# Turning of the input and the first norm of an encoder trunk, made one stage in three token groups

## The chip, the cores and the metric

The kernel runs on one core of a Trainium2 chip. The metric is the device time of one execution in microseconds (us), from the first to the last instruction and what the runtime puts around them; the median of the runs counts. The profile is of one execution of its own.

## The reference, cut to what matters

The kernel computes a trunk of two layers (neighbourhood attention, then RWKV-7 mixing, each followed by a gated MLP) on 1280 tokens of 1024 channels: 1024 tokens of a prompt and 256 of a sample. Everything is 32-bit. What the change touches is the very start, the norm in front of the attention's products:

```python
def _rms(x, g):
    xf = x.astype(jnp.float32)
    y = xf * lax.rsqrt(jnp.mean(xf * xf, axis=-1, keepdims=True) + RMS_EPS)
    return (y * g.astype(jnp.float32)).astype(x.dtype)
...
def neighbourhood_attention(h, w_qkv, w_o, q_gain, k_gain, rpb):
    qkv = (h @ w_qkv).reshape(b, rows, GRID_W, 3, N_HEADS, HEAD_DIM)
...
        hn = _rms(x, norm_mix[i])
            x = x + neighbourhood_attention(hn, ...)
```

The unnormed x is wanted again later, as the residual.

## The kernel before, in words

The kernel works with channels on the 128 partitions: x is held as 8 channel tiles (KT) of 128 channels by 1280 tokens (T), so that weights and activations meet in TensorE without a further turn. It is a chain of phases. Each allocates its tiles and semaphores, gives each engine a program of its own, and at its end clears its semaphores and waits at a barrier of all engines (`Phase.__exit__`, L50 to L55). So no instruction of a phase begins before the one in front of it has ended on every engine. Within a phase the order on an engine is written out by hand, and semaphores tie the engines together. Two phases concern us, and the first part of a third.

`transpose_in` (phase tin, L104 to L152) turns x. For each of ten blocks of 128 tokens SyncE loads 128 rows of 1024 channels (L121, 512 KB), TensorE turns them by eight transposes of 128 by 128 into PSUM (L132), VectorE copies the 1024 columns to SBUF (L143), and ScalarE issues the write to `xres` in DRAM (L150), which has runs of 512 bytes. Rows, PSUM and columns have two buffers each. SyncE loads block b once block b - 2 is turned; VectorE copies block b once the write of block b - 2 has landed.

`rms_norm` (phase an, L209 to L291) is called with `tile_order=True` inside `attention_inputs` (L1045), which owns its outputs `hh` and `hl`. SyncE loads the constant `ones`, then x back from `xres` in eight channel tiles (L227, 640 KB each), then the gain vector (L229). ScalarE squares a channel tile (L237), TensorE adds the squares over all channels by products with a matrix of ones (L256, in three token groups of 512, 512 and 256), with one semaphore for ones and gain (`small_in`, 32) in front of the first. After the eighth tile VectorE forms mean plus epsilon for each group (L264), ScalarE takes the root of all 1280 (L239), VectorE inverts them (L268). Then, for each channel tile k, VectorE multiplies x by gain and inverse root into `h` (L278, two buffers), ScalarE rounds the product to the high part `hh` (L245), and GpSimd subtracts to get the low part `hl` (L288). High and low parts are what the three-term products of the next phase multiply. They are written in an order of tiles that the attention wants: `tiled` and `by_tile` (L301 to L312) permute the tokens of the prompt (8 columns of a 64-wide grid together) and of the sample (32 columns), so L245 and L288 are two instructions a tile, of 1024 and 256 columns.

`qkv_products` (phase qkv, L592) follows. It loads a few constants (from L620 on) and the first weights, splits them on ScalarE (L732) and GpSimd (L660), and starts its products at L698. It has its own loads and starts all of them after the barrier.

```python
TOK_GROUPS = ((0, 512), (512, 512), (1024, 256))
CREDIT = 2
```

Later lines that serve as prices: L461 and L1191 spread roots over 128 by 128 by real 32-bit products (two records each, as at L256); L2289 and L2263 are a product of three operands on VectorE and the subtraction on GpSimd, of 512 and 256 columns, in the phase `rwkv_gate`.

## Time and profile before

| | |
|---|---|
| median of 3 runs | 4756.24 us (4748.13 to 4765.1) |
| the profiled execution | 4757.24 us |
| its span | 4755.3 us |
| mean granted TensorE clock | 0.947 of 2.4 GHz |
| TensorE busy (products) | 4244.9 us, 89% |
| VectorE busy | 1979.3 us, 42% |
| ScalarE busy | 1367.2 us, 29% |
| GpSimd busy | 1287.1 us, 27% |
| mean DMA rate | 78 GB/s |

The shares are means over phases with different limits. PE is TensorE, PEld its weight loads, DVE VectorE, ACT ScalarE, POOL GpSimd and SP SyncE; a q behind the name is the engine's instruction queue, where DMAs are issued. Names of tiles begin with the phase: `tin_`, `an_`, `al_`, `qkv_`. In a row of a timeline the first number is the start from the beginning of the span and the second the length, and the bracket tells for how long the engine had been idle and what ended that. An `xN` merges N instructions.

### The profile page before, as it was taken

What the parts mean: (1) busy time and instruction counts of PE and PEld (TensorE: products, weight loads), DVE (VectorE), ACT (ScalarE), POOL (GpSimd) and SP (SyncE); (2) the same over time, 40 slices, a digit from 0 to 9 for tenths busy, and PEclk for the clock granted to TensorE, in tenths of its full rate; (3) what the DMA queues carried; (4) which work ended last, traced back from release to release, by engine and by line L of the source; (5) the groups of instructions that cost most, each with busy time, mean ns of one, the idle gap of its engine ahead of it and who ended that gap; (6) DMA issues with size and microseconds to landing.
All of it is one profiled execution on the core that took longest, in us unless ns stands there. A gap on an engine that the chain in (4) does not pass through costs nothing. (4 is left out here: it accounts for less than half of the span.)

```text
span 4755.3 us, 111044 instructions
## 1 busy us (share of the span) xinstructions
PE 4244.9 (89%) x49032; PEld 3569.4 (75%) x49032; DVE 1979.3 (42%) x3539; ACT 1367.2 (29%) x2860; POOL 1287.1 (27%) x874
## 2 busy tenths in 40 slices
PE   3899988999999999797977888888878999999997
PEld 2688955888888887675756777777755888888886
DVE  3011045245153351325317778878733253252441
ACT  1111156211011111235414555555532211111110
POOL 1211033311111113411106656656612311111110
PEclk6899989999999999899978999999988999999998
DMA  4111242411312213121232222222132312313215
GB/s 133 57 57 60 71 126 81 124 42 37 128 40 72 89 39 107 55 75 47 83 96 66 76 76 76 76 75 77 54 123 80 113 36 63 103 40 102 62 50 165
DMA packets 402635, 372.31 MB, mean 78 GB/s; under 512 B 63056, under 2 KB 370512, under 8 KB 399984
## 3 DMA queue, kind: packets, MB, share of 16 engines
q1 hardware_dynamic: 390320, 354.75, 24.3%
q10 hardware_dynamic: 11840, 10.49, 0.6%
q8 instruction: 388, 6.36, 0.6%
q14 instruction: 87, 0.71, 0.1%
HBM read 257.68 MB, written 107.48 MB: 77 GB/s over the span
## 5 line engine op out<-in xcount | busy, mean ns | idle before, releaser
L422 POOL TENSOR_TENSOR f_wlow<-f_raw,f_whigh 128x1024 fp32r<-128x1024 f32 (+1 forms) x152 | 360.2, 2370 | 1670.8 <-ACT f_whigh L493 1670.8
L478 PE MATMUL f_ps<-fx_hh,f_whigh 128*128 128x512 f32 (+1 forms) x2112 | 529.9, 359 | 0.0
L478 PE MATMUL f_ps<-fx_hl,f_whigh 128*128 128x512 f32 (+1 forms) x2112 | 528.9, 358 | 0.0
L478 PE MATMUL f_ps<-fx_hh,f_wlow 128*128 128x512 f32 (+1 forms) x2112 | 528.5, 358 | 0.0
L493 ACT ACTIVATE f_whigh<-f_raw 128x1024 fp32r<-128x1024 f32 (+1 forms) x152 | 156.6, 1030 | 924.0 <-PE f_ps L478 895.2
L478 PEld LDWEIGHTS f_ps<-fx_hl,f_whigh 128*128 128x128 f32 x2112 | 349.0, 189 | 65.7
L478 PEld LDWEIGHTS f_ps<-fx_hh,f_wlow 128*128 128x128 f32 x2112 | 348.9, 189 | 65.3
L478 PEld LDWEIGHTS f_ps<-fx_hh,f_whigh 128*128 128x128 f32 x2112 | 349.1, 189 | 64.8
L478 PE MATMUL f_ps<-mo_oh,f_whigh 128*128 128x512 f32 (+1 forms) x1440 | 361.1, 359 | 25.7 <-POOL f_wlow L422 25.7
L478 PE MATMUL f_ps<-mo_ol,f_whigh 128*128 128x512 f32 (+1 forms) x1440 | 360.4, 359 | 0.0
L478 PE MATMUL f_ps<-mo_oh,f_wlow 128*128 128x512 f32 (+1 forms) x1440 | 360.0, 358 | 0.0
L547 DVE TENSOR_TENSOR f_xo<-f_ps,f_xo 128x512 f32<-128x512 f32 x168 | 90.8, 596 | 619.1 <-PE f_ps L478 587.0
L1610 PE MATMUL sc_inv_ps<-sc_tf,sc_bl 64*64 64x64 f32 x6400 | 297.8, 227 | 38.2 <-issue 25.3
L2091 POOL TENSOR_TENSOR sc_bl<-sc_bm,sc_m_level 128x512 f32<-128x512 f32 (+1 forms) x160 | 245.7, 1558 | 228.8 <-DVE sc_pc L1914 228.8
L478 PEld LDWEIGHTS f_ps<-mo_oh,f_whigh 128*128 128x128 f32 x1440 | 240.5, 189 | 69.0 <-POOL f_wlow L422 26.3
L1610 PEld LDWEIGHTS sc_inv_ps<-sc_tf,sc_bl 64*64 64x64 f32 x6400 | 245.8, 136 | 60.1 <-issue 56.1
L478 PEld LDWEIGHTS f_ps<-mo_ol,f_whigh 128*128 128x128 f32 x1440 | 240.1, 188 | 43.0
L478 PEld LDWEIGHTS f_ps<-mo_oh,f_wlow 128*128 128x128 f32 x1440 | 240.1, 188 | 42.8
L1206 PE MATMUL ri_ps<-ri_xh,ri_whigh 128*128 128x512 f32 (+1 forms) x672 | 184.3, 385 | 76.9 <-DVE ri_xl L1322 75.2
L1621 PE MATMUL sc_inv_ps<-sc_pt,sc_rf 64*64 64x64 f32 x5120 | 230.0, 225 | 17.9 <-issue 17.7
L1621 PEld LDWEIGHTS sc_inv_ps<-sc_pt,sc_rf 64*64 64x64 f32 x5120 | 190.7, 136 | 19.2 <-issue 19.0
L568 DVE TENSOR_TENSOR f_gp<-f_ps,f_rs 128x1024 f32<-128x1024 f32 x44 | 54.0, 1226 | 356.7 <-PE f_ps L478 327.0
(267 smaller groups left out, 8458.0 us busy)
## 6 DMA issues: line engine op xcount, KB each, us to landing
f_xo<-xres SPq DMA_DIRECT2D x64, 640.0 KB
xres<-f_xo SPq DMA_DIRECT2D x56, 640.0 KB, 2.9
f_raw<-in_ffn_w_gate SPq DMA_DIRECT2D x44, 512.0 KB
f_raw<-in_ffn_w_up SPq DMA_DIRECT2D x44, 512.0 KB
sc_rk<-rkvl SPq DMA_DIRECT2D x80, 256.0 KB
rkvl<-ri_ot SPq DMA_DIRECT2D x28, 640.0 KB, 2.9
f_raw<-in_ffn_w_down SPq DMA_DIRECT2D x32, 448.0 KB
qkv_raw<-in_na_w_qkv SPq DMA_DIRECT2D x24, 512.0 KB, 5.5
```

The lines of the kernel that those rows point to most:

```text
L422: nc.gpsimd.tensor_tensor(wlow[:, m % 2, 0:kt], raw[:, 0:kt], whigh[:, m % 2, 0:kt].bitcast(F32), ALU.subtract).then_inc(cut_lo, 1)
L478: last = nc.tensor.matmul(ps[:, m % 2, n, 0:count], w[:, m % 2, k], x[:, k, t0:t0 + count], start=(k == 0 and w is whigh and x is xh), sto ...
L493: nc.scalar.activation(whigh[:, m % 2, 0:kt], raw[:, 0:kt], ACT.Copy).then_inc(cut_hi, 1)
L547: last = nc.vector.tensor_tensor(dst, src, old, ALU.add)
L568: nc.vector.tensor_tensor(gp[:, 1:1025], flat(s), rs[:, 0:1024], ALU.mult)
L1206: last = nc.tensor.matmul(ps[:, m % 2, q, 0:count], w[:, m % 2, k], src[:, k, t0:t0 + count], start=(k == 0 and w is whigh and src is xh), ...
L1610: return nc.tensor.matmul(p_ps[z][side(h, z), s * C:(s + 1) * C], bl[rows, G % 2, z, k, s], tf[rows, G % 2, z, s], start=True, stop=True)
L1621: return nc.tensor.matmul(t_ps[z][halves[h], s * C:(s + 1) * C], rf[rows, G % 3, z, s], pt[rows, z, s], start=True, stop=True)
L2091: nc.gpsimd.tensor_tensor(bl[:, G % 2, z, k:k + ks], src, mask, ALU.mult).then_inc(done[z], 1)
```

## The change

`transpose_in` and `rms_norm` go, and `turned_norm` takes the place of both, as the phase an inside `attention_inputs`. It keeps the turned x in SBUF (`xt`) and reads nothing back. The rows of all ten blocks have buffers of their own, and SyncE issues their loads one after the other. Squares and sums are made by token block of 128 instead of by channel tile: ScalarE squares 8 by 128 columns, and TensorE makes eight products of 128 columns a block, after the turn of the next block. Mean, root, inverse, product, high and low part are made for each of three token groups (blocks 0 to 3, 4 to 7, 8 and 9), group 0 between the copies of later blocks. `h` has four buffers of 512 columns. The write of a block to `xres` is issued by ScalarE right behind the block's square, and ScalarE waits for all ten at the end of the phase. The permuted order of the outputs is the same. What is computed is the same.

In the diff a line that is only "..." marks what is left out.

```diff
-def transpose_in(nc, x, xres, consts):
...
+def turned_norm(nc, x, xres, gain, consts, out_hi, out_lo):
+
+    NX = T // P
+    first_of = (0, 4, 8)
+    last_of = (3, 7, 9)
+
+    def group_of(b):
+        return min(b // 4, 2)
+
+    def parts(t, gi):
+        if gi == 2:
+            return t[:, T_PROMPT:T].rearrange("p (j r c) -> p j r c", j=T_SAMPLE // P, c=SC2)
+        rows = t[:, 0:T_PROMPT].rearrange("p (j r c) -> p j r c", j=T_PROMPT // P, c=TC)
+        return rows[:, :, 8 * gi:8 * gi + 8, :]
+
+    def by_rows(t, gi):
+        if gi == 2:
+            return t[:, 0:T_SAMPLE].rearrange("p (r j c) -> p j r c", j=T_SAMPLE // P, c=SC2)
+        return t.rearrange("p (r j c) -> p j r c", j=T_PROMPT // P, c=TC)
+
+    with Phase(nc, "an") as ph:
+        xt = ph.sb("xt", [P, KT, T])
+        rows = ph.sb("rows", [P, NX, D])
+        sq = ph.sb("sq", [P, 2, KT, P])
+        rs = ph.sb("rs", [P, T])
+        h = ph.sb("h", [P, 4, 512])
+        g = ph.sb("g", [P, KT])
         ident = ph.sb("ident", [P, P])
+        ones = ph.sb("ones", [P, P])
+        turn_ps = ph.ps("turn_ps", [P, 2, KT, P])
+        sum_ps = ph.ps("sum_ps", [P, 3, 512])
+        ident_in, ones_in, gain_in, stored = (ph.sem(n) for n in ("ident_in", "ones_in", "gain_in", "stored"))
+        rows_in = ph.sems("rows_in", NX)
+        turned, copied, squared, summed = (ph.sem(n) for n in ("turned", "copied", "squared", "summed"))
+        averaged, rooted, inverted = (ph.sem(n) for n in ("averaged", "rooted", "inverted"))
+        h_done, hi_done, lo_done = (ph.sem(n) for n in ("h_done", "hi_done", "lo_done"))
         with nc.Block() as block:
             @block.sync
             def _(sp):
                 sp.dma_start(ident[:], consts["ident"]).then_inc(ident_in, 16)
+                for b in range(NX):
+                    sp.dma_start(rows[:, b], x[b * P:(b + 1) * P, :]).then_inc(rows_in[b], 16)
+                    if b == 1:
+                        sp.dma_start(ones[:], consts["ones"]).then_inc(ones_in, 16)
+                with nc.allow_non_contiguous_dma("gain by channel"):
+                    sp.dma_start(g[:], gain.rearrange("(k p) -> p k", p=P)).then_inc(gain_in, 16)
             @block.tensor
             def _(pe):
+                def turn(b):
+                    pe.wait_ge(rows_in[b], 16)
+                    if b >= 2:
+                        pe.wait_ge(copied, b - 1)
+                    for k in range(KT):
+                        last = nc.tensor.transpose(turn_ps[:, b % 2, k], rows[:, b, k * P:(k + 1) * P], ident[:])
+                    last.then_inc(turned, 1)
+
+                def sum_squares(b):
+                    pe.wait_ge(squared, b + 1)
+                    gi = group_of(b)
+                    at = (b - first_of[gi]) * P
+                    for k in range(KT):
+                        last = nc.tensor.matmul(sum_ps[:, gi, at:at + P], ones[:], sq[:, b % 2, k], start=(k == 0), stop=(k == KT - 1))
+                    last.then_inc(summed, 1)
+
                 pe.wait_ge(ident_in, 16)
+                turn(0)
+                pe.wait_ge(ones_in, 16)
+                for b in range(1, NX):
+                    turn(b)
+                    sum_squares(b - 1)
+                sum_squares(NX - 1)
             @block.vector
             def _(dve):
+                def copy_out(b):
+                    dve.wait_ge(turned, b + 1)
+                    nc.vector.tensor_copy(xt[:, :, b * P:(b + 1) * P], turn_ps[:, b % 2]).then_inc(copied, 1)
+
+                def average(gi):
+                    t0, n = TOK_GROUPS[gi]
+                    dve.wait_ge(summed, last_of[gi] + 1)
+                    nc.vector.tensor_scalar(rs[:, t0:t0 + n], sum_ps[:, gi, 0:n], 1.0 / D, RMS_EPS, ALU.mult, ALU.add).then_inc(averaged, 1)
+
+                def invert(gi):
+                    t0, n = TOK_GROUPS[gi]
+                    dve.wait_ge(rooted, gi + 1)
+                    nc.vector.reciprocal(rs[:, t0:t0 + n], rs[:, t0:t0 + n]).then_inc(inverted, 1)
+                    dve.wait_ge(inverted, gi + 1)
+                    dve.wait_ge(copied, last_of[gi] + 1)
+
+                def scale(gi, k):
+                    t0, n = TOK_GROUPS[gi]
+                    m = gi * KT + k
+                    if m >= 4:
+                        dve.wait_ge(lo_done, m - 3)
+                    nc.vector.scalar_tensor_tensor(h[:, m % 4, 0:n], xt[:, k, t0:t0 + n], g[:, k:k + 1], rs[:, t0:t0 + n],
+                                                   ALU.mult, ALU.mult).then_inc(h_done, 1)
+
+                for b in range(NX):
+                    copy_out(b)
+                    if b == 4:
+                        average(0)
+                    if b == 5:
+                        invert(0)
+                        dve.wait_ge(gain_in, 16)
+                    if 5 <= b < 9:
+                        scale(0, 2 * (b - 5))
+                        scale(0, 2 * (b - 5) + 1)
+                    if b == 8:
+                        average(1)
+                invert(1)
+                for k in range(KT):
+                    scale(1, k)
+                    if k == 3:
+                        average(2)
+                invert(2)
+                for k in range(KT):
+                    scale(2, k)
             @block.scalar
             def _(act):
+                def square(b):
+                    act.wait_ge(copied, b + 1)
+                    if b >= 2:
+                        act.wait_ge(summed, b - 1)
+                    nc.scalar.activation(sq[:, b % 2], xt[:, :, b * P:(b + 1) * P], ACT.Square).then_inc(squared, 1)
+                    act.dma_start(xres[:, :, b * P:(b + 1) * P], xt[:, :, b * P:(b + 1) * P]).then_inc(stored, 16)
+
+                def root(gi):
+                    t0, n = TOK_GROUPS[gi]
+                    act.wait_ge(averaged, gi + 1)
+                    nc.scalar.activation(rs[:, t0:t0 + n], rs[:, t0:t0 + n], ACT.Sqrt).then_inc(rooted, 1)
+
+                def high(gi, k):
+                    m = gi * KT + k
+                    act.wait_ge(h_done, m + 1)
+                    nc.scalar.activation(parts(out_hi[:, k], gi), by_rows(h[:, m % 4], gi), ACT.Copy).then_inc(hi_done, 1)
+
+                for b in range(NX):
+                    square(b)
+                    if b == 4:
+                        root(0)
+                    if 5 <= b < 9:
+                        high(0, 2 * (b - 5))
+                        high(0, 2 * (b - 5) + 1)
+                    if b == 8:
+                        root(1)
+                for k in range(KT):
+                    high(1, k)
+                    if k == 3:
+                        root(2)
+                for k in range(KT):
+                    high(2, k)
+                act.wait_ge(stored, 16 * NX)
+
+            @block.gpsimd
+            def _(pool):
+                def low(gi, k):
+                    m = gi * KT + k
+                    pool.wait_ge(hi_done, m + 1)
+                    nc.gpsimd.tensor_tensor(parts(out_lo[:, k], gi), by_rows(h[:, m % 4], gi), parts(out_hi[:, k].bitcast(F32), gi),
+                                            ALU.subtract).then_inc(lo_done, 1)
+
+                for gi in range(3):
+                    for k in range(KT):
+                        low(gi, k)
...
-def rms_norm(nc, name, xres, gain, consts, out_hi, out_lo, tile_order=False):
...
-def tiled(t):
...
-def attention_inputs(nc, xres, gain, w_qkv, q_gain, k_gain, qkn, vtok, consts):
+def attention_inputs(nc, x, xres, gain, w_qkv, q_gain, k_gain, qkn, vtok, consts):
     with Phase(nc, "al") as ph:
...
-        rms_norm(nc, "an", xres, gain, consts, hh, hl, True)
+        turned_norm(nc, x, xres, gain, consts, hh, hl)
...
-    transpose_in(nc, a["x"], xres, consts)
-    attention_inputs(nc, xres, a["norm_mix"][0], a["na_w_qkv"][0], a["na_q_gain"][0], a["na_k_gain"][0], qkn, vtok, consts)
+    attention_inputs(nc, a["x"], xres, a["norm_mix"][0], a["na_w_qkv"][0], a["na_q_gain"][0], a["na_k_gain"][0], qkn, vtok, consts)
```

## Rows read from the trace of the kernel before

**Rows 1.** The page: the span of the profiled execution, core 0

```profile
span 4755.3 us, 111044 instructions
```

**Rows 2.** Busy time by stretch: start:end, length, busy of PE, PEld, DVE, ACT, POOL, clock, DMA

```profile
0.00:43.82 43.82, 18.51 (x80) 15.11 (x80) 12.25 (x10) 0.00 (x0) 0.20 (x4) 0.64 0.81 241
43.82:59.93 16.11, 0.00 (x0) 0.00 (x0) 0.00 (x0) 3.82 (x3) 0.00 (x0) 0.50 0.89 330
59.93:79.25 19.32, 19.28 (x48) 9.76 (x48) 0.00 (x0) 8.90 (x7) 0.00 (x0) 0.90 0.00 0
79.25:90.40 11.15, 0.00 (x0) 0.00 (x0) 9.78 (x5) 1.27 (x1) 0.00 (x0) 0.72 0.00 0
90.40:125.43 35.03, 0.00 (x0) 0.00 (x0) 18.45 (x8) 10.90 (x16) 29.33 (x16) 0.50 0.00 0
125.43:142.20 16.77, 0.00 (x1) 0.03 (x1) 0.15 (x1) 3.82 (x2) 4.65 (x2) 0.50 0.52 133
```

**Rows 3.** Timeline of the turning, 0 to 43.8 us: start, length, engine, line

```profile
5.34 3.67 PE L132 MATMUL tin_ps<-tin_ident,tin_rows 128*128 128x128 f32 x16 [5.34 <-DMA tin_rows<-in_x]
7.43 1.23 DVE L143 COPY tin_cols<-tin_ps 128x1024 f32<-128x1024 f32 x1 [7.43 <-PE tin_ps L132]
...
11.25 1.09 PE L132 MATMUL tin_ps<-tin_ident,tin_rows 128*128 128x128 f32 x8 [2.24 <-DMA tin_rows<-in_x]
...
15.08 1.96 PE L132 MATMUL tin_ps<-tin_ident,tin_rows 128*128 128x128 f32 x8 [2.74 <-DMA tin_rows<-in_x]
```

**Rows 4.** Timeline of the norm and of what follows it

```profile
76.30 1.28 ACT L239 ACT_TABLE_LOAD   x1
...
82.21 8.15 DVE L268 RECIPROCAL an_rs<-an_rs 128x1280 f32<-128x1280 f32 x1 [1.33 <-ACT an_rs L239]
...
96.48 3.59 DVE L278 SCALAR_TENSOR_TENSOR an_h<-an_xt,an_g,an_rs 128x1280 f32<-128x1280 f32 x1 [3.06 <-POOL al_hl L288]
...
105.15 3.60 DVE L278 SCALAR_TENSOR_TENSOR an_h<-an_xt,an_g,an_rs 128x1280 f32<-128x1280 f32 x1 [2.91 <-POOL al_hl L288]
...
126.23 0.34 SPq L620 DMA_DIRECT2D qkv_ident<-in_c_ident  x1
```

**Rows 5.** Groups by line and form, 0 to 130 us: busy, mean ns of one

```profile
L288 POOL TENSOR_TENSOR al_hl<-an_h,al_hh 128x1024 fp32r<-128x1024 f32 x8 | 20.3, 2536 | 95.6 <-ACT al_hh L245 95.6
...
L237 ACT ACTIVATE an_sq<-an_xt 128x1280 f32<-128x1280 f32 x8 | 10.2, 1270 | 21.0 <-PE an_ps L256 17.5 <-DMA an_xt<-xres 3.5
...
L288 POOL TENSOR_TENSOR al_hl<-an_h,al_hh 128x256 fp32r<-128x256 f32 x8 | 9.5, 1188 | 0.0
L245 ACT ACTIVATE al_hh<-an_h 128x1024 fp32r<-128x1024 f32 x8 | 8.5, 1057 | 27.9 <-DVE an_h L278 27.8
...
L245 ACT ACTIVATE al_hh<-an_h 128x256 fp32r<-128x256 f32 x8 | 3.2, 400 | 0.0
L264 DVE TENSOR_SCALAR an_rs<-an_ps 128x512 f32<-128x512 f32 x2 | 1.3, 684 | 40.0 <-PE an_ps L256 40.0
```

**Rows 6.** Sources L2289 and L2263, in a later stage: ns minimum/median/maximum

```profile
L2289 DVE SCALAR_TENSOR_TENSOR rg_t<-rg_bt,rg_prm,rg_t x24: 484/750/753, 3527.7 to 3641.1; 128x512 f32<-128x512 f32 x16, 128x256 f32<-128x256 f32 x8
...
L2263 POOL TENSOR_TENSOR mo_ol<-rg_t,mo_oh x24: 723/1270/1300, 3531.2 to 3642.7; 128x512 fp32r<-128x512 f32 x16, 128x256 fp32r<-128x256 f32 x8
```

**Rows 7.** Timeline of later stages: real 32-bit products of 128 columns

```profile
968.77 1.05 PE L461 MATMUL f_extra<-f_ident,f_rc 128*128 128x128 f32 x8
...
1899.45 4.38 PE L1191 MATMUL ri_ps<-ri_ident,ri_rc 128*128 128x128 f32 x20 [0.75 <-DVE ri_rc L1296]
```

**Rows 8.** Busy time by stretch, as rows 2, for the granted clock (after POOL)

```profile
10.00:15.00 5.00, 1.09 (x8) 0.86 (x8) 0.27 (x1) 0.00 (x0) 0.00 (x0) 0.74 0.88 250
...
65.00:80.00 15.00, 14.21 (x41) 7.28 (x39) 0.75 (x2) 8.18 (x7) 0.00 (x0) 1.00 0.00 0
```

**Rows 9.** Source L150 (ns of one issue) and tile an_xt (its eight loads)

```profile
L150 ACTq DMA_DIRECT2D xres<-tin_cols x10: 548/549/682, 8.8 to 39.4; - x10
...
DMA to landing us min/median/max: 4.1/7.2/10.3
```

More of the change, by code:

```diff
@@ L116, in _ @@
                 sp.dma_start(ident[:], consts["ident"]).then_inc(ident_in, 16)
-                sp.sem_inc(turned, CREDIT)
-                with sp.Fori(0, T // P // 2) as j:
-                    for s in range(2):
-                        sp.wait_ge(turned, j * 2 + (s + 1))
-                        sp.dma_start(rows[:, s, :], x[bass.ds(j * 2 * P + s * P, P), :]).then_inc(rows_in[s], 16)
+                for b in range(NX):
+                    sp.dma_start(rows[:, b], x[b * P:(b + 1) * P, :]).then_inc(rows_in[b], 16)
+                    if b == 1:
+                        sp.dma_start(ones[:], consts["ones"]).then_inc(ones_in, 16)
@@ L123, in _ @@
+                with nc.allow_non_contiguous_dma("gain by channel"):
+                    sp.dma_start(g[:], gain.rearrange("(k p) -> p k", p=P)).then_inc(gain_in, 16)
             @block.tensor
             def _(pe):
-                pe.wait_ge(ident_in, 16)
-                pe.sem_inc(copied, CREDIT)
-                with pe.Fori(0, T // P // 2) as j:
-                    for s in range(2):
-                        pe.wait_ge(rows_in[s], j * 16 + 16)
-                        pe.wait_ge(copied, j * 2 + (s + 1))
-                        for k in range(KT):
-                            last = nc.tensor.transpose(ps[:, s, k, :], rows[:, s, k * P:(k + 1) * P], ident[:])
-                        last.then_inc(turned, 1)
+                def turn(b):
[5 more added lines that the diff above has]
+                    last.then_inc(turned, 1)
@@ L135, in _ @@
+                for b in range(1, NX):
+                    turn(b)
+                    sum_squares(b - 1)
+                sum_squares(NX - 1)
             @block.vector
             def _(dve):
-                for s in range(2):
-                    dve.sem_inc(stored[s], 16)
-                with dve.Fori(0, T // P // 2) as j:
-                    for s in range(2):
-                        dve.wait_ge(turned, j * 2 + (s + 1 + CREDIT))
-                        dve.wait_ge(stored[s], j * 16 + 16)
-                        nc.vector.tensor_copy(cols[:, s], ps[:, s]).then_inc(copied, 1)
+                def copy_out(b):
+                    dve.wait_ge(turned, b + 1)
+                    nc.vector.tensor_copy(xt[:, :, b * P:(b + 1) * P], turn_ps[:, b % 2]).then_inc(copied, 1)
@@ L145, in _ @@
+                invert(1)
[6 more added lines that the diff above has]
+                    scale(2, k)
             @block.scalar
             def _(act):
-                with act.Fori(0, T // P // 2) as j:
-                    for s in range(2):
-                        act.wait_ge(copied, j * 2 + (s + 1 + CREDIT))
-                        act.dma_start(xres[:, :, bass.ds(j * 2 * P + s * P, P)], cols[:, s]).then_inc(stored[s], 16)
```

88 lines of the change are left out of this document (removed).

## The prediction

> **What bounds it now.** The span [rows 1] is 4755.3 us and the profiled execution took 4757.2 us; the median of the three runs is 4756.2, so sums against this execution can stand for the median, and I give them as they come out. About 0.3% (14.3 us) is what a measurement of this kernel can tell from no change.
>
> I read first the busy time by stretch [rows 2]. Only one phase runs at a time, since each ends in a barrier of all engines, so what the first 125.43 us cost is paid in full, and what follows begins 0.8 us after them with SyncE's first load of the product phase [rows 4]. Five stretches make them up. The turning lasts 43.82 us, with TensorE busy for 18.5 and VectorE for 12.3. Then 16.11 us go to reading x back, with no TensorE at all. The sums of squares take 19.32 us, TensorE full. Mean, root and inverse take 11.15 us, nearly all of it VectorE. The scaling and splitting take 35.03 us, with GpSimd busy for 29.3. No two of them overlap. Then the timelines [rows 3, 4] give the order inside, and the groups by form [rows 5] the price of one instruction.
>
> **The last stretch.** VectorE's product of 1280 columns takes 3.59 us where GpSimd is busy beside it, and the next such one starts 8.67 us later [rows 4], two channel tiles on: 4.34 us a tile. In a later stage the same kinds take 0.750 us (VectorE, 512 columns), 0.484 (256), 1.270 (GpSimd, 512) and 0.723 (256) [rows 6]; that is 1.04 and 2.14 ns a column. By these a tile needs 3.09 us of GpSimd (1024 and 256 columns), which leaves 1.25 of VectorE's 1.55 us that is not covered. So the two take turns rather than run together. Scaled to one instruction each, a pair of 512 columns costs 1.27 + (0.75 - 0.30) = 1.72, with a hand-over 1.75 us, and one of 256 columns 0.93.
>
> **What goes.** The read-back (16.11 us) and its wait for the gain vector go altogether. The writes of x stay, ten of them, but no later work waits for one, apart from ScalarE's last wait. The rest is moved so that it can overlap.
>
> **The new stage, step by step.** Its clock starts with the kernel. SyncE issues all loads at once. The first block lands as now, and TensorE starts at 5.34 [rows 3]. The eight loads of the read-back landed 4.1 to 10.3 us after issue [rows 9], and that stretch moved 330 GB/s [rows 2]: a block of 524 kB each 1.6 us, so the tenth is there at about 20 us, well before its turn. The gain's load is behind them and is wanted after 27 us: nothing.
>
> TensorE per block: eight transposes at 1.09 us (clock up) or 1.96 (down) [rows 3], then eight products of 128 columns, two records each. Eight such records took 1.05 us in one place, 20 took 4.38 in another [rows 7], so sixteen cost about 1.9 or 3.5 us. A block costs 3.0 us at 2.4 GHz and 5.5 at 1.2. The first two blocks are turned as now in 3.67 us, to 9.0. Block 0 is copied by 8.66 (7.43 + 1.23), its square (1.27 us for 1280 columns, less 256 at 0.86 ns, the slope of L245: 1.05) is there at 9.8, and its sum ends at about 12.0. From a block's turn to its square 2.6 us pass, and TensorE has 3.0 us of other work meanwhile, so it does not wait. Three more blocks: the fourth sum ends at 21.0.
>
> Then the first group's chain. The mean is 0.68 us [rows 5] on VectorE, to 21.8. ScalarE is later: block 4 is turned at 19.1, copied at 20.5, squared at 21.6; the write's issue takes 0.55 [rows 9], the table load 1.28 [rows 4], the root 0.62 (the 1057 ns of 1024 columns less 512 at 0.86), so 24.2. **This is the one issue that stands on the path.** The inverse is 8.15 us for 1280 columns, so 3.26 for 512: 27.6. One product (0.75) and ScalarE's high part (0.62) later, with hand-overs, GpSimd starts at 29.2.
>
> From 27.6 to the end of group 0, VectorE has eight products and the copies of blocks 6 to 8 (3 x 1.23). With nothing beside it this is 9.7 us, to 37.3. Since the products take turns with GpSimd, I pay six of them at the 1.75 of the pair after GpSimd's start, and part of a copy: 40. TensorE waits here for copies that stand behind products, but its seventh and eighth sums are done by 38. Then mean 0.68 and copy 1.23, the root beside it (42.0), inverse 3.26 (45.3), product and high part: GpSimd starts group 1 at 46.9, having stood idle some 4 us.
>
> Group 1 is eight pairs, 14.0 us, and group 2 eight, 7.4: 68.3. Three products of group 1 can be made ahead of GpSimd's first, so I take 68. Group 2's mean, root and inverse (1.63 us) stand beside GpSimd's work on group 1, with four buffers between; without that cover they would cost some 3 us. ScalarE's other nine issues (4.9 us) and ten squares (10.5) are hidden, as ScalarE has under 35 us of work in 68. The writes were issued one each 3.4 us before and TensorE's pace is about the same, so the last lands before 50, hidden too. SyncE passes no wait between its loads, and GpSimd's queue gets only the subtractions.
>
> The sum: 125.4 - 68 = 57.4 us off; 4757.2 - 57.4 = 4699.8, say **4700**. The stretch from 125.43 to 142.20 is moved and not changed: TensorE has been idle before it in both kernels.
>
> **Unknown costs.** How GpSimd and VectorE share in group order isn't in the trace. From one side, no turns at all: 8 x 1.27 + 8 x 0.72 after 46.9 gives 63, 5 us sooner. From the other, they take turns and VectorE's inverse of group 2 holds GpSimd off too: 1.6 us later. I take turns without the inverse, since that is what row 96.48 [rows 4] shows for the product. The Trainium skill (SBUF — State Buffer, SBUF: two separate sides) says that the shared port pair is an exclusive lock, held for the whole instruction, by a VectorE operation with two SBUF inputs or in a two-port mode against a GpSimd one; the trace agrees for the product. If that took in the inverse, the sum would be 4701.4 instead of 4699.8.
>
> **The rivals.**
> - *TensorE stays at 1.2 GHz* through the new stage. For it: the granted clock fell to the lower level in the turning, 0.74 in the stretch from 10 to 15 us [rows 8] and 1.96 us for eight transposes at 15.08 [rows 3]. TensorE had paused before that, waiting for rows and copies, and the new stage has such pauses too. Against it: the clock was up at 11.25 after 3.67 us of turning without a break, and it held 1.00 through the sums from 65 to 80 us [rows 8], which also wait a little for squares. The price: the fourth sum at 29.1 (5.34 + 5 x 1.96 + 4 x 3.5) and the eighth at 50.9 (nine turns, eight sums); plus 0.68 + 0.62 + 3.26 + 0.75 + 0.62 = 56.9, plus 21.4, less what is made ahead: 78, so 4710. The Trainium skill (TensorE: Matmul & The Clock Gate, What's actually happening) calls the throttled state the default, which activity releases; by that, a TensorE that others keep waiting would make this the result. Chance 0.22.
> - *VectorE and GpSimd run together* with smaller tiles: 4757.2 - 62.5 = 4695. Against it is row 96.48. Chance 0.08.
> - *The change doesn't do what it says*: the new orders hold each other up (VectorE's copies behind products that wait for GpSimd, TensorE's turns behind those copies, sums behind the turns) until the parts follow one another again, and only the read-back is gone: 4757.2 - 16.1 = 4741. Against it: GpSimd needs 10.2 us for eight of 512 columns and buffers for four stand between. Chance 0.05.
> - *Slower: each write's issue holds ScalarE until the transfer has gone.* The place is the ScalarE queue between a block's square and what is behind it, the root, high parts and next square, for which TensorE, VectorE and GpSimd wait. The price is up to 10.3 us each, the longest landing [rows 9]. ScalarE would then be the bound: 8.7 + 10 x (1.05 + h) + 8 x 0.62 + 0.62 + 21.4 = 46.2 + 10h, with h the hold. With 10.3 this is 149.2, so 24 us more: 4781. It decides from h = 7.9. Against it: the ten issues took 0.548 to 0.682 us [rows 9] with the DMA engines busy for 0.81 of that stretch [rows 2]. For it: never more than two were outstanding. Chance 0.03.
>
> **How the numbers follow.** My forecast of 4700 gets 0.62. The likeliest one's own range is 4693 to 4707 (63 to 71 us for the stage, and the runs' scatter of up to 9 us round their median, of which about half stays in a median of three). The rival above it, at 4710, adds the top, the one at 4695 nothing new below: 4689 to 4716 holds these three cases but for their tails, and leaves out the two others. All cases are faster but the slower one and half of the one at 4741, which is close to the bound of 14.3: 0.95 faster, 0.03 within 0.3%, 0.02 slower.
>
> **What would show it.** Right: the first phase's last subtraction ends at 64 to 72 us; TensorE's records come without gaps of over 1 us up to the fourth sum, at about 21; GpSimd's first subtraction starts at about 29, with a gap of 3 to 5 us between groups 0 and 1 and none between 1 and 2; issues on ScalarE stay at 0.55 us; the product phase is the same length as now. Wrong: a fourth sum near 29 with 0.5 granted (first rival); group 1 in under 11.5 us (second); a stage over 100 us; issues of several us; or a changed length of anything after the first phase.

## The result, and the profile after

The changed kernel took **4695.15 us** (median of four runs, 4691.62 to 4701.67) against 4758.95 us for the kernel before in the same comparison: a ratio of 0.987, with a 95% interval of 0.9848 to 0.9892, so 1.3% or 64 us less. In a later comparison this kernel's median was 4701.94 us (five runs) and the kernel before's 4763.44 (nine runs), a ratio of 0.9877 (0.9858 to 0.9895). The forecast was 4700 us, in a range of 4689 to 4716.

Timeline of the changed kernel, first phase and the first load of the next one (start, length, engine, line; L158 is the turn, L166 the sums, L186 the mean, L191 the inverse, L231 the issue of a write, L236 the root, L265 the subtraction):

```profile
5.39 3.53 PE L158 MATMUL an_turn_ps<-an_ident,an_rows 128*128 128x128 f32 x16 [5.39 <-DMA an_rows<-in_x]
...
9.73 2.05 PE L166 MATMUL an_sum_ps<-an_sq,an_ones 128*128 128x128 f32 x16 [0.81 <-ACT an_sq L230]
...
13.96 3.08 ACTq L231 DMA_DIRECT2D xres<-an_xt  x1
...
17.17 2.88 ACTq L231 DMA_DIRECT2D xres<-an_xt  x1
...
20.16 1.52 ACTq L231 DMA_DIRECT2D xres<-an_xt  x1
20.34 0.69 DVE L186 TENSOR_SCALAR an_rs<-an_sum_ps 128x512 f32<-128x512 f32 x1 [1.09 <-PE an_sum_ps L166]
...
23.00 0.63 ACT L236 ACTIVATE an_rs<-an_rs 128x512 f32<-128x512 f32 x1
...
23.67 3.35 DVE L191 RECIPROCAL an_rs<-an_rs 128x512 f32<-128x512 f32 x1 [1.23 <-ACT an_rs L236]
...
28.55 5.85 POOL L265 TENSOR_TENSOR al_hl<-an_h,al_hh 128x512 fp32r<-128x512 f32 x4 [28.10 <-ACT al_hh L241]
...
30.74 2.05 PE L166 MATMUL an_sum_ps<-an_sq,an_ones 128*128 128x128 f32 x16 [3.19 <-ACT an_sq L230]
...
45.72 19.42 POOL L265 TENSOR_TENSOR al_hl<-an_h,al_hh 128x512 fp32r<-128x512 f32 x16 [4.17 <-ACT al_hh L241]
...
54.58 1.74 DVE L191 RECIPROCAL an_rs<-an_rs 128x256 f32<-128x256 f32 x1
...
66.00 0.34 SPq L644 DMA_DIRECT2D qkv_ident<-in_c_ident  x1
```

These answer to [rows 3, 4]. The last subtraction ends at 45.72 + 19.42 = 65.14, and the next phase starts at 66.00 instead of 126.23: **60.2 us sooner**. The summed GpSimd stretch of 19.42 us holds all of groups 1 and 2 without a pause; in front of it GpSimd had been idle for 4 us.

Busy time by stretch of the changed kernel, to be read as [rows 2]:

```profile
0.00:65.14 65.14, 31.61 (x240) 29.45 (x240) 48.14 (x40) 27.76 (x39) 31.34 (x28) 0.83 0.50 164
...
10.00:15.00 5.00, 5.00 (x47) 5.00 (x47) 1.40 (x2) 2.11 (x2) 0.00 (x0) 1.00 1.03 407
...
45.70:65.14 19.44, 0.00 (x0) 0.00 (x0) 18.14 (x16) 8.02 (x16) 19.42 (x16) 0.50 0.00 0
```

Where five stretches stood one behind the other there is one, with VectorE busy for 48.1 of 65.1 us (the time for which an instruction is held off counts as busy). From 10 to 15 us TensorE is full, at a granted clock of 1.00, and the DMA engines are full as well, at 407 GB/s; the old turning had 0.81 and 241 in the mean.

The span fell by 55.6 us and not by 60.2. The remainder of the kernel, from the first load of the product phase to the end, was 4629.1 us in the profile before and 4633.7 in this one, and nothing in it was changed. The experiments show what that is: the twelve profiles of the table below gave 4628.1 to 4641.6 us for it, most of that spread in the scan of the second layer (1026.0 to 1041.8 us from its first load to that of the phase behind it). The two medians differ by 63.8 us, which is more than the first phase gained; that excess lies inside the same scatter. **So the first phase is measured within some tenths by where it ends in a profile, and the whole kernel only within some us.** The experiments are judged by the first.

### The profile page after: what moved, and what is told of

The parts are those of the page before. It is cut to its first block and busy times, and to the rows that moved or that the text cites. A ratio compares the mean times of both kernels' runs of the same rounds, so it can differ in the third digit from the quotient of the medians.

```text
span 4699.7 us, 111143 instructions
## 1 busy us (share of the span) xinstructions
PE 4241.2 (90%) x49144; PEld 3576.5 (76%) x49144; DVE 1985.4 (42%) x3557; ACT 1370.5 (29%) x2872; POOL 1289.0 (27%) x882
## 5 line engine op out<-in xcount | busy, mean ns | idle before, releaser
L502 PEld LDWEIGHTS f_ps<-fx_hh,f_whigh 128*128 128x128 f32 x2112 | 349.1, 189 | 65.1
L502 PEld LDWEIGHTS f_ps<-fx_hh,f_wlow 128*128 128x128 f32 x2112 | 348.9, 189 | 65.1
L2115 POOL TENSOR_TENSOR sc_bl<-sc_bm,sc_m_level 128x512 f32<-128x512 f32 (+1 forms) x160 | 245.9, 1559 | 232.7 <-DVE sc_pc L1938 232.7
L1645 PE MATMUL sc_inv_ps<-sc_pt,sc_rf 64*64 64x64 f32 x5120 | 228.1, 225 | 21.9 <-issue 21.4
```

The source lines that it names most:

```text
L502: last = nc.tensor.matmul(ps[:, m % 2, n, 0:count], w[:, m % 2, k], x[:, k, t0:t0 + count], start=(k == 0 and w is whigh and x is xh), sto ...
L1645: return nc.tensor.matmul(t_ps[z][halves[h], s * C:(s + 1) * C], rf[rows, G % 3, z, s], pt[rows, z, s], start=True, stop=True)
L2115: nc.gpsimd.tensor_tensor(bl[:, G % 2, z, k:k + ks], src, mask, ALU.mult).then_inc(done[z], 1)
```

## The experiments

Each kernel ran once with a profile, the last three also in five timed runs each. "Ends" is the end of the last subtraction of the first norm.

| kernel | ends, us | next phase starts, us | rest of the span, us |
|---|---|---|---|
| before | 125.4 | 126.2 | 4629.1 |
| changed | 65.1 | 66.0 | 4633.7 |
| changed, serial | 96.5 | 97.4 | 4635.7 |
| changed, writes by SyncE | 63.6 | 64.4 | 4632.2 |
| changed, root in PSUM | 60.2 | 61.1 | 4633.2 |
| changed, writes twice | 72.9 | 73.7 | 4628.1 |
| changed, early products | 64.9 | 65.8 | 4640.1 |
| before, ten buffers | 116.5 | 117.3 | 4641.6 |
| before, root in PSUM | 118.2 | 119.0 | 4639.3 |
| first better version | 60.4 | 61.3 | 4636.3 |
| changed, again | 65.2 | 66.0 | 4629.0 |
| second better version | 56.6 | 57.5 | 4637.6 |

**1. Where does the gain come from?** The changed kernel with its parts made to follow one another.

```diff
-                for b in range(1, NX):
-                    turn(b)
-                    sum_squares(b - 1)
+                for b in range(NX):
+                    turn(b)
+                for b in range(NX):
+                    sum_squares(b)
...
-                    act.wait_ge(copied, b + 1)
+                    act.wait_ge(copied, NX)
...
+                    dve.wait_ge(summed, NX)
```

(The ten writes are issued by ScalarE in front of the first square, and the three groups are scaled last, one after the other.)

> The new stage with x kept in SBUF and all loads issued at once, but its parts made to follow one another: squares only after all ten copies, means only after all sums, all three inverses before the first product. My theory (about 37 us of the gain come from the read-back being gone and from the turning no longer waiting for its own writes, about 23 us from the overlap of the groups): the turning ends at about 22 us instead of 38, the first phase at about 88 us, so 23 us longer than the changed kernel's 65.1 and 37 shorter than before. Rival (what counts is the overlap alone, and the read-back is the only thing otherwise gained): the turning ends at about 38 as before, and the phase at 105 to 110.

Timeline of the serial version (L180 copy, L233 issue of the writes, L248 subtraction):

```profile
8.55 20.47 ACTq L233 DMA_DIRECT2D xres<-an_xt  x10
...
19.31 1.23 DVE L180 COPY an_xt<-an_turn_ps 128x1024 f32<-128x1024 f32 x1 [0.26 <-PE an_turn_ps L158]
...
63.80 32.73 POOL L248 TENSOR_TENSOR al_hl<-an_h,al_hh 128x512 fp32r<-128x512 f32 x24 [63.35 <-ACT al_hh L229]
```

The last copy ends at 20.5 us, near the theory's 22 and far from the rival's 38. The phase ends at 96.5, 8.5 us later than expected, and the row of the issues says why: the ten issues last until 29.0 us, 8.5 after the last copy, and ScalarE can't square before. So of the 60.2 us, 28.8 (126.2 - 97.4) come from what is gone or no longer waited for, and 31.4 from overlap, 8.5 of these the hiding of ScalarE's own issues. I had not listed that last one. It belongs to this order, which puts all ten issues in front of the first square; without it the split would be the 37 and 23 of the theory.

**2. What did the old turning wait for?** The kernel before, with ten buffers for rows and columns in the turning and nothing else changed.

```diff
-        rows = ph.sb("rows", [P, 2, D])
-        cols = ph.sb("cols", [P, 2, KT, P])
+        rows = ph.sb("rows", [P, NX, D])
+        cols = ph.sb("cols", [P, NX, KT, P])
```

> The kernel before, with ten buffers for rows and for turned columns in the turning phase, so that neither loads nor copies wait for a transfer. Nothing else is changed. Theory (the old turning phase was bound by 10.5 MB of transfers, which its end has to wait for; the new stage hides the writes under the norm): VectorE's last copy is at about 21 us, but the phase still takes 33 to 38 us instead of 43.8. Rival (it was the waits for two buffers): the phase takes 23 to 26 us.

Its timeline (L136 copy; L228 is the first instruction of the norm), and its busy time from 20 us on:

```profile
10.68 9.86 DVE L136 COPY tin_cols<-tin_ps 128x1024 f32<-128x1024 f32 x8 [0.48 <-PE tin_ps L129]
...
33.75 1.28 ACT L228 ACT_TABLE_LOAD   x1 [33.75 <-PEq L54]
```

```profile
20.00:33.70 13.70, 0.00 (x0) 0.00 (x0) 0.54 (x1) 0.00 (x0) 0.00 (x0) 0.55 0.96 284
```

The last copy ends at 20.5, but the phase at 33.7, and the DMA engines are busy for 0.96 of the time between. So 10.1 of the old phase's 43.8 us were waits for two buffers. Without them 13 us are left after the last copy, in which the barrier waits for writes; in the kernel before, where a copy waits for the write two blocks back, that drain is 4.6 us (39.3 to 43.8). The theory holds. The changed stage hides both: its last write was issued at 41 us, and 24 us of work are left then.

**3. The issues on ScalarE**, first moved to SyncE:

```diff
-                    act.dma_start(xres[:, :, b * P:(b + 1) * P], xt[:, :, b * P:(b + 1) * P]).then_inc(stored, 16)
...
+                for b in range(NX):
+                    sp.wait_ge(copied, b + 1)
+                    sp.dma_start(xres[:, :, b * P:(b + 1) * P], xt[:, :, b * P:(b + 1) * P]).then_inc(stored, 16)
```

> The changed kernel with the ten writes of x issued by SyncE behind the loads, each on the copy of its block. Theory (the issues hold ScalarE: three of them took 3.1, 2.9 and 1.5 us, and the fifth square and the table load stand behind them): the first root starts at about 21.8 instead of 23.0 and the phase ends 1.0 to 1.4 us sooner, at about 64. Rival (hidden behind TensorE's sums and VectorE's copies): the phase ends within 0.3 us of 65.1.

```profile
21.41 0.63 ACT L239 ACTIVATE an_rs<-an_rs 128x512 f32<-128x512 f32 x1
...
44.13 19.42 POOL L267 TENSOR_TENSOR al_hl<-an_h,al_hh 128x512 fp32r<-128x512 f32 x16 [4.15 <-ACT al_hh L244]
```

Root and GpSimd's last stretch are both 1.6 us earlier than in the changed kernel's rows. Of this 0.25 is a first row that landed sooner (TensorE started at 5.14 instead of 5.39), so 1.3 us are the issues', inside the 1.0 to 1.4 expected. Then doubled:

```diff
                     act.dma_start(xres[:, :, b * P:(b + 1) * P], xt[:, :, b * P:(b + 1) * P]).then_inc(stored, 16)
+                    act.dma_start(spare[:, :, b * P:(b + 1) * P], xt[:, :, b * P:(b + 1) * P]).then_inc(stored, 16)
```

> The changed kernel with every write of a block issued twice by ScalarE, the second to a scratch of its own, which nobody reads. Theory (an issue waits while the DMA engines are full, as they were between 12 and 28 us): the issues of the first six blocks take 2 to 4 us each, ScalarE becomes the bound of the first 40 us, and the phase ends 8 to 15 us later. Rival (an issue costs 0.55 us and the three long ones had another cause): the phase ends 1 to 2 us later.

Timeline of that version (L232 and L233 are the two issues, L231 the square), and its busy time from 10 to 20 us:

```profile
10.05 6.57 ACTq L232 DMA_DIRECT2D xres<-an_xt  x1
...
16.66 2.96 ACTq L233 DMA_DIRECT2D spare<-an_xt  x1
...
19.73 1.06 ACT L231 ACTIVATE an_sq<-an_xt 128x1024 f32<-128x1024 f32 x1 [8.62 <-issue]
...
53.43 19.42 POOL L267 TENSOR_TENSOR al_hl<-an_h,al_hh 128x512 fp32r<-128x512 f32 x16 [3.85 <-ACT al_hh L243]
```

```profile
10.00:20.00 10.00, 6.90 (x48) 6.66 (x46) 2.46 (x3) 1.33 (x2) 0.00 (x0) 1.00 1.07 373
```

One issue lasts 6.57 us and the one behind it 2.96, while the DMA engines are full (share 1.07, 373 GB/s), and the third square comes at 19.73 where it came at 13.95. The phase ends 7.7 us later, just under the 8 to 15 of the theory and far from the rival's 1 to 2. Part of this is TensorE's clock: behind a pause of 3.9 us the sum at 20.84 took 3.78 us, at a granted clock of 0.50. From 27 us on most issues took 0.55 to 1 us again.

So the issues held ScalarE. That they wait because the DMA engines are full, as my theory had it, the rows don't bear out. From the version with the root in PSUM (experiment 4), the third issue and the busy time beside it; from the serial version, its first three issues (ns minimum/median/maximum); from the kernel before, the copy of block 2, which waits until the first write has landed:

```profile
16.03 0.54 ACTq L231 DMA_DIRECT2D xres<-an_xt  x1
```

```profile
16.00:16.60 0.60, 0.60 (x8) 0.60 (x7) 0.00 (x0) 0.58 (x1) 0.00 (x0) 1.00 1.08 429
```

```profile
L233 ACTq DMA_DIRECT2D xres<-an_xt x3: 542/665/4962, 8.5 to 11.5; - x3
```

```profile
16.14 1.22 DVE L143 COPY tin_cols<-tin_ps 128x1024 f32<-128x1024 f32 x1 [5.87 <-DMA xres<-tin_cols]
```

An issue took 0.54 us with the DMA engines full (share 1.08, 429 GB/s), and in every version with ScalarE's issues the first two took at most 0.8. The third write's issue ended between 16.4 and 17.0 us whenever it began: at 10.05 (doubled), 11.5 (serial), 13.96 (changed) or 16.03. In the kernel before, the first write landed at 16.1, and there no third write was issued while two were outstanding. The loads alone are not the cause either: in the serial version the last one had landed at 18.2, and the six issues from 19.4 on still took 0.9 to 2.0 us each. **All this fits an issue that waits for earlier writes of its own queue, the third for the first,** with the load on the DMA engines setting how long that is. No run varied the number of outstanding writes by itself, so it is not shown. An issue of 0.55 us is a safe price only with at most two writes outstanding, as in the kernel before.

**4. Do VectorE and GpSimd take turns?** The inverse root goes to PSUM, so that the product reads only one operand from SBUF.

```diff
-                    nc.vector.reciprocal(rs[:, t0:t0 + n], rs[:, t0:t0 + n]).then_inc(inverted, 1)
+                    nc.vector.reciprocal(sum_ps[:, gi, 0:n], rs[:, t0:t0 + n]).then_inc(inverted, 1)
...
-                    nc.vector.scalar_tensor_tensor(h[:, m % 4, 0:n], xt[:, k, t0:t0 + n], g[:, k:k + 1], rs[:, t0:t0 + n],
+                    nc.vector.scalar_tensor_tensor(h[:, m % 4, 0:n], xt[:, k, t0:t0 + n], g[:, k:k + 1], sum_ps[:, gi, 0:n],
```

> The changed kernel with the inverse root written to PSUM, so that VectorE's product reads only one operand from SBUF. Theory (VectorE's product with two SBUF operands and GpSimd's subtraction take turns): products of 512 columns fall from a mean of 1.25 us to about 0.8, subtractions from 1.56 to about 1.27 and of 256 columns from 0.88 to 0.72; groups 1 and 2 take about 16 us from GpSimd's first instruction of group 1 instead of 19.4, that instruction comes 2 to 3 us sooner, and the phase ends at 58 to 60 us instead of 65.1. Rival (the hand-over through ScalarE sets the pace): no change of more than 0.5 us.

Groups by form, first of the changed kernel, then of this version:

```profile
L265 POOL TENSOR_TENSOR al_hl<-an_h,al_hh 128x512 fp32r<-128x512 f32 x16 | 24.4, 1559 | 33.6 <-ACT al_hh L241 33.6
...
L200 DVE SCALAR_TENSOR_TENSOR an_h<-an_xt,an_g,an_rs 128x512 f32<-128x512 f32 x16 | 19.1, 1245 | 0.1
...
L265 POOL TENSOR_TENSOR al_hl<-an_h,al_hh 128x256 fp32r<-128x256 f32 x8 | 6.8, 882 | 0.0
```

```profile
L265 POOL TENSOR_TENSOR al_hl<-an_h,al_hh 128x512 fp32r<-128x512 f32 x16 | 19.8, 1267 | 34.5 <-ACT al_hh L241 34.5
...
L200 DVE SCALAR_TENSOR_TENSOR an_h<-an_xt,an_g,an_sum_ps 128x512 f32<-128x512 f32 x16 | 11.3, 743 | 1.3 <-POOL al_hl L265 1.3
...
L265 POOL TENSOR_TENSOR al_hl<-an_h,al_hh 128x256 fp32r<-128x256 f32 x8 | 5.5, 726 | 0.0
```

The subtraction falls from 1559 to 1267 ns, the product from 1245 to 743, and the subtraction of 256 columns from 882 to 726. Its timeline:

```profile
9.73 3.78 PE L166 MATMUL an_sum_ps<-an_sq,an_ones 128*128 128x128 f32 x16 [0.70 <-ACT an_sq L230]
...
44.95 15.27 POOL L265 TENSOR_TENSOR al_hl<-an_h,al_hh 128x512 fp32r<-128x512 f32 x16 [3.64 <-ACT al_hh L241]
```

Groups 1 and 2 take 15.3 us instead of 19.4, and the phase ends at 60.2 instead of 65.1, just outside the 58 to 60 expected. GpSimd's start of group 1 came only 0.8 us sooner and not 2 to 3. Two slow sums stand in between. The first one took 3.78 us in this run instead of 2.05 (first row); the mean of group 0 came 1.5 us later (21.88 against 20.34) and the root 0.7. The seventh, at 31.47, took 3.51 us at a granted clock of 0.56, and VectorE then stood for 1.8 us in front of the copy of block 8. The same edit in the kernel before:

```diff
-                nc.vector.reciprocal(rs[:], rs[:]).then_inc(rs_done, 1)
+                root = ps.rearrange("p g n -> p (g n)")[:, 0:T]
+                nc.vector.reciprocal(root, rs[:]).then_inc(rs_done, 1)
```

> The kernel before with the inverse root written to PSUM, nothing else. Theory (VectorE's product with two SBUF operands shuts GpSimd out for its length, and the old last stretch of 35.0 us is the sum of the two): the stretch falls to 26 to 28 us, GpSimd's subtraction of 1024 columns from a mean of 2.54 us to about 2.33. Rival (the two buffers of h and the hand-over set the pace): 33 us or more.

```profile
90.95 3.01 DVE L279 SCALAR_TENSOR_TENSOR an_h<-an_xt,an_g,an_ps 128x1280 f32<-128x1280 f32 x2
...
93.97 24.20 POOL L289 TENSOR_TENSOR al_hl<-an_h,al_hh 128x1024 fp32r<-128x1024 f32 x16 [93.52 <-ACT al_hh L245]
97.02 1.55 DVE L279 SCALAR_TENSOR_TENSOR an_h<-an_xt,an_g,an_ps 128x1280 f32<-128x1280 f32 x1 [3.07 <-POOL al_hl L289]
```

The product takes 1.55 us beside GpSimd where it took 3.59 [rows 4], and the stretch is 27.2 us (90.95 to 118.17) instead of 35.0, inside the 26 to 28 of the theory; the subtraction of 1024 columns has a mean of 2.33 us, as expected.

**5. TensorE's clock.** Five products on a zeroed tile, before the first rows land. They add nothing to the result.

```diff
+                pe.wait_ge(zeroed, 1)
+                for _ in range(5):
+                    nc.tensor.matmul(sum_ps[:, 2, 0:256], zero[:, 0:P], zero[:], start=True, stop=True)
                 pe.wait_ge(ident_in, 16)
                 turn(0)
```

> The changed kernel with five products of 256 columns on a zeroed tile, made by TensorE while it waits for the first rows. In the runs so far the first two blocks were turned at the slow pitch (3.5 to 3.65 us for both) and the first sum took 2.05 us in two runs and 3.78 in two others. Theory (the clock goes up only after TensorE has worked for a while, and the loads leave it idle until 5.1 to 5.4 us): the first sixteen transposes take 2.1 to 2.7 us, the first sum 2.05, and the fourth sum is ready 1 to 1.5 us sooner than the 20.3 of the changed kernel. Rival (the first transposes are slow for another reason, such as the rows still landing): 3.5 to 3.7 us as before, and nothing gained.

```profile
5.62 2.27 PE L160 MATMUL an_turn_ps<-an_ident,an_rows 128*128 128x128 f32 x16
...
19.75 0.69 DVE L191 TENSOR_SCALAR an_rs<-an_sum_ps 128x512 f32<-128x512 f32 x1 [1.05 <-PE an_sum_ps L168]
...
30.37 3.78 PE L168 MATMUL an_sum_ps<-an_sq,an_ones 128*128 128x128 f32 x16 [3.19 <-ACT an_sq L236]
```

The first sixteen transposes take 2.27 us instead of 3.53 once TensorE has worked before them, as the theory says, and the rival is out. The profile's granted clock can't confirm it: it reads 1.00 there in both kernels. The fourth sum is ready only 0.6 us sooner (19.75 against 20.34) and not 1 to 1.5, as two issues of over 3 us held the squares up as in the changed kernel. And in this run the seventh sum, behind TensorE's pause of 3.2 us, took 3.78 us instead of 2.05; at the end 0.2 us are left of the gain. Of seven profiles with that pause, five have the slow sum behind it (3.5 to 3.8 us) and two, both of the changed kernel, don't.

**6. Versions meant to beat both.** The first puts the writes on SyncE and the root in PSUM (experiments 3 and 4) together and changes the order: copies 6 and 7 right behind the first two products, the inverse of group 1 in front of copies 8 and 9, and the sum of block 7 in front of the turn of block 8.

```diff
+                scale(0, 0)
+                scale(0, 1)
+                copy_out(6)
+                copy_out(7)
+                for k in range(2, 6):
+                    scale(0, k)
+                average(1)
+                scale(0, 6)
+                scale(0, 7)
+                invert(1)
+                scale(1, 0)
+                scale(1, 1)
+                copy_out(8)
```

> A version meant to beat both kernels: the changed kernel with the writes issued by SyncE, the inverse root in PSUM, and another order: VectorE copies blocks 6 and 7 right behind the first two products, inverts group 1 before it copies blocks 8 and 9, and TensorE sums block 7 before it turns block 8. By the rows of the changed kernel and of the three trials: GpSimd starts at 27 us, group 1 at 40 to 41 instead of 45.7, and the first phase ends at 55 to 57 us instead of 65.1. So about 8 to 10 us under the changed kernel. Rival (VectorE, which is nearly full until then, only moves the gap): group 1 starts at 43 or later and the phase ends at 58 to 60 us.

```profile
29.20 5.47 PE L170 MATMUL an_sum_ps<-an_sq,an_ones 128*128 128x128 f32 x32 [3.19 <-ACT an_sq L247]
...
43.70 6.76 PE L170 MATMUL an_sum_ps<-an_sq,an_ones 128*128 128x128 f32 x32 [7.28 <-ACT an_sq L247]
...
50.49 0.42 DVE L194 TENSOR_SCALAR an_rs<-an_sum_ps 128x256 f32<-128x256 f32 x1 [4.17 <-PE an_sum_ps L170]
...
54.94 5.49 POOL L290 TENSOR_TENSOR al_hl<-an_h,al_hh 128x256 fp32r<-128x256 f32 x8 [0.15 <-ACT al_hh L257]
```

Its busy time over the seventh sum:

```profile
29.20:32.70 3.50, 3.50 (x17) 3.50 (x18) 2.62 (x4) 3.25 (x5) 2.11 (x3) 0.52 1.00 279
```

GpSimd started group 1 at 41.5, half a microsecond behind the 40 to 41 expected, but the phase ended at 60.4, near the rival's 58 to 60, for another reason: TensorE was without work for 3.2 us, as in the changed kernel, and then, by my order, for 7.3; behind the first pause the granted clock was 0.52, behind the second 0.55. The sums of blocks 6 and 7 took 5.47 us and those of 8 and 9 6.76, against 4.0 for two at the fast pitch, and VectorE's last mean waited for them until 50.49. The whole kernel, 4699.41 us (4693.41 to 4708.76), can't be told from the changed one beside it, at 4701.94 (4696.99 to 4714.84).

> The changed kernel again, unaltered, as the measure for the version beside it. The first phase ends at 64.5 to 67 us, depending on whether the first sum is made at the slow clock. The remainder of the kernel, which nothing here touches, took 4628 to 4636 us in six profiles; it should do so again, with no relation to the first phase.

That one ended its first phase at 65.2 us, and the rest of its span was 4629.0 us, both as expected. But the range that I had given for the rest, 4628 to 4636, came from six profiles and left out three others taken before this run, at 4639.3 to 4641.6; it was too narrow.

The second version turns block 8 between the sums of 6 and 7 and block 9 behind them, and fills TensorE's three pauses.

```diff
+                turn(7)
+                stay_warm(6)
+                sum_squares(6)
+                turn(8)
+                sum_squares(7)
+                turn(9)
+                sum_squares(8)
+                stay_warm(12)
+                sum_squares(9)
```

> The second version meant to beat both. Against the first one, TensorE turns block 8 between the sums of blocks 6 and 7 and block 9 right behind them, and fills its three long pauses (before the first rows, before the sum of block 6, before that of block 9) with products on a zeroed tile, which feed nothing. Theory (in the first version the pauses of 3.2 and 7.3 us took the clock down, the sums of blocks 6, 8 and 9 were made at 1.2 GHz, and GpSimd waited for them 2.6 us in front of the last two tiles of group 1): every sum takes 2.05 us or less, the mean of group 1 is ready at about 34, GpSimd starts group 1 at 40 to 41 and goes on without a pause of over 1.3 us, and the first phase ends at 55 to 58 us instead of 60.4. Rival (the order of VectorE's and ScalarE's work set those waits, not the clock): the phase ends at 60 us or later. The whole kernel then stands 7 to 10 us under the changed kernel, which its scatter from run to run half hides.

```profile
26.14 2.75 PE L178 MATMUL an_idle_ps<-an_zero 128*128 128x256 f32 x12
...
29.50 2.05 PE L173 MATMUL an_sum_ps<-an_sq,an_ones 128*128 128x128 f32 x16 [0.59 <-ACT an_sq L260]
...
34.24 0.69 DVE L207 TENSOR_SCALAR an_rs<-an_sum_ps 128x512 f32<-128x512 f32 x1 [0.56 <-PE an_sum_ps L173]
...
43.24 2.05 PE L173 MATMUL an_sum_ps<-an_sq,an_ones 128*128 128x128 f32 x16 [1.18 <-ACT an_sq L260]
43.78 12.82 POOL L302 TENSOR_TENSOR al_hl<-an_h,al_hh 128x512 fp32r<-128x512 f32 x14 [0.23 <-ACT al_hh L270]
```

(L178 are the filling products, L173 the sums.) The sums are back at 2.05 us, the mean of group 1 comes at 34.24, and GpSimd goes through the last fourteen subtractions in one stretch of 12.82 us. The phase ends at **56.6 us**. The order and the filling products came in together, so which of the two kept the clock up is not shown. Over the whole kernel: **4689.06 us** (five runs, 4676.76 to 4697.10), a ratio to the kernel before of 0.9848 (0.9833 to 0.9863). Its median is 6 to 13 us under the two of the changed kernel and the intervals of the ratios overlap, so over the whole kernel it is not shown to be the faster of the two; shown is a first phase that is 8.5 us shorter.

## Why the prediction was right

**The bound and the parts.** That the phases don't overlap, so that the first 125.4 us are paid in full, held: the product phase began 60.2 us sooner, and the stretch behind it kept its length within the scatter of the profiles (4629.1 and 4633.7 us). Forecast were 57.4.

**The order of events**, forecast against measured: first sum done 12.0 and 11.8; mean of group 0 21.0 and 20.3; root done 24.2 and 23.6; inverse 27.6 and 27.0; GpSimd's start 29.2 and 28.6; VectorE done with group 0 40 and 39.2; GpSimd's start of group 1 46.9 and 45.7, after a pause of 4 (4.2 measured); end 68 and 65.1. The step is 0.6 us early from the fourth sum on, and 1.2 at GpSimd's start of group 1. The rest of the difference is the pair: I took 1.75 and 0.93 us, with a hand-over, and the eight and eight took 19.4 us instead of 21.4. By the rows of the products in group 1 a pair took 1.67 us. The hand-over was hidden by the four buffers, so 1.72 without it would have been nearer.

**The term that was wrong** is the issue of a write, "0.55" and "ScalarE's other nine issues are hidden". They took 0.54 to 3.08 us. In front of the root it was 1.52 us instead of 0.55, and the two before it had held up the squares in turn; experiment 3 puts the cost at 1.3 us in all. In the sum it was covered by TensorE, which took 2.66 us a block (11.62 to 14.28) and not 3.0. Two errors met there, and that they cancelled was luck. (The 1.9 us that I took for a sum is also less than the 2.1 that eight records in 1.05 us give [rows 7]; start to start, a sum took 1.79 us and a turn 0.87.) What I had against the last rival was that ten issues took 0.55 to 0.68 with the DMA engines busy for 0.81 of the stretch [rows 9]. That was true with at most two writes outstanding, which I had named as the argument for it, and given too little weight. The new stage issues a third while two are on their way. **So the slower rival's danger is real**: ScalarE was held for 3 us, and for 6.6 when the writes were doubled. But the first two issues were free, so an issue doesn't wait for its own transfer, as that rival had it, and its point of decision, 7.9 us for each of ten, was far off.

**The bounds of the unknown.** Does VectorE's inverse hold GpSimd off? It ran from 54.58 to 56.32 in the changed kernel. The subtraction that was under way inside that time, from tile al_hl at 55.8 us:

```profile
L265 POOL TENSOR_TENSOR al_hl<-an_h,al_hh x1: 1259/1259/1259, 55.7 to 55.7; 128x512 fp32r<-128x512 f32 x1
```

1259 ns is the length of a subtraction alone (1267 in the mean of the version with the root in PSUM), so it was not held, and the 1.6 us of that bound don't apply. For the product the Trainium skill (SBUF — State Buffer, SBUF: two separate sides) has an exclusive lock on a shared port pair, taken by a VectorE operation with two SBUF inputs; both kernels agree, as one operand moved to PSUM took 4.1 us from groups 1 and 2 and 7.8 from the old last stretch.

**The rivals.** The slow clock for the whole stage did not come: the seventh and eighth sums took 2.05 us, as the first did. But it does come in pieces, behind pauses, and costs up to 1.7 us for each sum; experiments 5 and 6 show it. By the Trainium skill (TensorE: Matmul & The Clock Gate, What's actually happening) the slow state is the default, and activity releases it. The trace agrees for the first transposes: 3.53 us for sixteen after an idle start, 2.27 us when TensorE had worked before. Working together at full speed (second rival) is what the root in PSUM brings, not the smaller tiles. That the orders would hold each other up (third) did not happen, but a weak form did: between groups 0 and 1 GpSimd stood for 4.2 us, as forecast.

**What I had not seen** is the split of the gain. I counted 16.1 us for the read-back and left the rest to overlap. By experiments 1 and 2 some 10 us of the old turning were waits for two buffers, and with ten buffers 13 us remain that only drain its writes before a barrier. The sum was right all the same, because it was made forward, from the new stage's own steps, and not as a list of savings.

What stays open: why the same instructions found the clock up at the first sum in four of six profiles and not in the other two, what exactly an issue on ScalarE waits for, and why the scan's length varies by 16 us. None was tried.

## What to carry to other kernels

Where a phase ends in a barrier, look at what its DMA engines do after its last compute instruction: a drain that the next stage could cover is as good as compute removed. Cost a merged stage forward, from its own chain of events, and take a DMA's issue time from a row with as many transfers of the same queue outstanding as the new order has. If GpSimd and VectorE share the work of a stream, put one operand of VectorE's instructions into PSUM and see whether the subtraction falls back to its length alone.

## What the runs showed of the hardware that I had not expected

A DMA's issue from ScalarE can block its queue, and the engine's computing instructions behind it wait: 3.08 us in the changed kernel and 6.57 with the writes doubled, each time for the third write, against 0.54 to 0.8 for the first two and for a third that came at 16.03 us with the DMA engines just as full (1.08). On SyncE's queue, behind the ten loads, the first write's issue already took 5.43 us.

The granted clock shown early in a trace, up to 13 us, is 1.00 even where the instructions have the slow pitch. In the version with the root in PSUM the first sum took 3.78 us, and its row says

```profile
9.73:13.50 3.77, 3.77 (x17) 3.77 (x18) 0.56 (x1) 1.06 (x1) 0.00 (x0) 1.00 1.02 410
```

while sums of 3.5 to 3.78 us later on have 0.50 to 0.56. Early in a trace the length of the instructions is the better witness. The same sixteen products of the first sum took 2.05 us in four profiles and 3.78 in two, with the same program up to there but for the issuing engine of the writes.

A row of the busy time counts an instruction that is held off by the other engine as busy: VectorE's product of 512 columns was 1245 ns in the mean beside GpSimd and 743 with its second operand in PSUM.
